# Gain and shift of each layer's last normalisation, spread over the partitions by sixteen products inside the expert loop

## The chip, the cores and the metric

The kernel runs on one core of a Trainium2 chip. The metric is the time of one execution on the device in microseconds (us). A core has TensorE (PE, with a row of its own for weight loads, PEld), VectorE (DVE), ScalarE (ACT), GpSimd (POOL), SyncE (SP) and 16 DMA engines. All memories named below are SBUF tiles, except `ps`, the eight PSUM banks of 128 × 512 f32.

## The reference

A trunk of two layers over 512 tokens of width 1024. Each layer has a mixer, a cross attention into 256 memory tokens and a mixture of 32 experts (two for each token), and after each of the three comes a layer normalisation:

```python
for l in range(DEPTH):                                   # DEPTH = 2
    x = layer_norm(ALPHA * x + mixer(x), ln_g[l, 0], ln_b[l, 0])
    xa = memory_cross_attn(x, mem, ...)
    x = layer_norm(ALPHA * x + xa, ln_g[l, 1], ln_b[l, 1])
    ff = hierarchical_moe(x, ...)    # silu(x @ w1[e]) * (x @ w3[e]) @ w2[e], gated
    x = layer_norm(ALPHA * x + ff, ln_g[l, 2], ln_b[l, 2])
# layer_norm(x, g, b) = (x - mean) * rsqrt(var + eps) * g + b, over the last axis
```

## The kernel before

Tokens lie on the partitions in four tiles of 128 (`xs`, 128 × 4 × 1024). The normalisation of such a tile needs the gain and the shift, 1024 values each, on all 128 partitions: the tile `gb` (128 × 2 × 1024, one plane for each). `load_gb(site)` (L2110) fills it by two DMAs from POOL's queue, each of which reads one row of `ln_g` or `ln_b` 128 times (512 KB each). `site` counts the normalisations: 3l, 3l+1 and 3l+2 in layer l. For site 3l+2, the one after the experts, it is called at the second pair of the expert loop.

The expert loop takes the 32 experts in 16 pairs (`PAIRS`), 64 slots for each expert, so 128 gathered rows for a pair. For pair p:

- POOL gathers the rows of pair p into `xg[p % 2]` (a tile of `area_b`) by an indirect DMA (L2148). It runs two pairs ahead, and the gather of pair p waits until TensorE has turned the rows of pair p−2 (L1139).
- SyncE loads six tiles of 2 MB a pair (`load_moe`, L686; in the first and the last pair as halves, L693, or columns, L703): w1 and w3 of either expert, and w2 of both. The tiles go round through seven slots in layer 0 and eight in layer 1 (`ring`, `area_x`, `area_kv`), and each load waits until TensorE has finished with what its slot held. The order of the loads and of the slots is fixed in `place_tiles`.
- TensorE computes the hidden products of the first expert (`hidden`, L1170, and L1160 in the first and last pair), brings half of the results of pair p−1 back to the tokens (L1241, L1242), then does the second expert's hidden products, turns the hidden rows (L1181), turns the gathered rows of pair p+1 (L1139) into bank BX, the other half of the results of pair p−1, and the output products (L1210, L1197).
- ScalarE applies SiLU to either hidden result (L1475) and copies the turned rows out of the banks (L1467, L1479); VectorE multiplies, subtracts and adds into `xs`.

Two loads of the next layer lie inside the loop of layer 0: at pair 3 a tile of `wk_x` with two key pieces on TensorE (L922, `loop_piece`), at pair 8 one of `wv_x` with two value pieces (L940). They use bank BX too. At pair 0 TensorE computes the gate table (L1107), which VectorE copies (L1964 to L1967, `take_gates`) and then signals as `gate_ready`.

`schedule()` decides which PSUM bank each job uses and in which turn: `begin` makes TensorE wait until the turn before has been drained from that bank. Each engine's program is written in the order in which it runs; nothing is reordered. The part of `work` at `work[:, 0, 0:128]` holds one-hot tables of the router until the gate table is done.

VectorE waits for `gb` before the first tile of a normalisation (L1632) and reads it in L1637 and L1647.

Of the kernel before, what the change touches and what calls it, by code (L numbers as in the profile page):

```python
# [8 lines left out]
P = 128  # L9
# [6 lines left out]
HALF = 512  # L16
# [54 lines left out]
V_SLOT, ROUTER_PAIR = 2, 5  # L71
ROUTER_PARTS = GROUPS + 1
HALVED = (0, PAIRS - 1)
MID_FILLS = (3, 2)
# [4 lines left out]
def schedule():  # L79
# [5 lines left out]
    def job_at(b, *name):  # L85
        jobs[name] = (b, uses[b])
        uses[b] += 1
# [54 lines left out]
    def moe_jobs(l):  # L142
# [9 lines left out]
        for p in range(PAIRS):  # L152
# [4 lines left out]
            if extra:  # L157
                job_at(BX, extra, 1, LOOP_TILE[extra], 1)
            if p == 0:
                job_at(BC0, "gate_table", l)  # L160
            else:
                chunk_jobs(p - 1, range(4))
# [222 lines left out]
def trunk(nc, x, mem, w_in_even, w_pool, pool_scale, ln_v_g, ln_v_b, w_spatial, b_spatial,  # L385
# [6 lines left out]
    with ExitStack() as ctx:  # L392
# [100 lines left out]
        wr_shift = flat[:, D:D + KD * NROUTE].rearrange("p (k n) -> p k n", k=KD)  # L493
        ln_rows = work[0:2 * KD, 1, HALF:HALF + P]
        ln_cols = area_b[:, 4096:4096 + 2 * KD]
        gain_sum, shift_sum = area_e[:, 2560 - NROUTE:2560], area_b[:, 4160 - NROUTE:4160]
# [65 lines left out]
        gb_landed = sem("gb_landed")  # L562
        router_landed = sem("router_landed")
        fold_ready = sem("fold_ready")
        ln_rows_landed = sem("ln_rows_landed")
# [188 lines left out]
        def _(pe):  # L754
# [178 lines left out]
            def loop_piece(what, n):  # L933
                (key_piece if what == "k" else value_piece)(1, LOOP_TILE[what], n)

            def value_piece(l, c, m):
                w = weights("v", l, c)
                dst, done = begin("v", l, c, m)
                for k in range(KD):
                    mm = pe.matmul(dst, memt[:, k, m * P:(m + 1) * P], w[:, k, :], start=(k == 0), stop=(k == KD - 1))  # L940
                mm.then_inc(done, 1)
# [302 lines left out]
            def experts(l):  # L1244
# [3 lines left out]
                for p in range(PAIRS):  # L1248
# [5 lines left out]
                    if extra:  # L1254
                        loop_piece(extra, 1)
                    if p:
                        back_to_tokens(at_, p - 1, range(4))
# [67 lines left out]
        def _(act):  # L1325
# [161 lines left out]
            def experts(l):  # L1487
# [3 lines left out]
                for p in range(PAIRS):  # L1491
# [4 lines left out]
                    if extra:  # L1496
                        loop_piece(extra, 1)
                    silu(at_, p, 1, (p, 0))
                    keep_turned(at_, p, 0)
# [59 lines left out]
        def _(dve):  # L1559
# [58 lines left out]
            def layer_norm(site, residual, ahead=False, between=lambda t: None, beside=None):  # L1618
# [9 lines left out]
                def centre(t, begun):  # L1628
                    pieces, norm = begun
                    turn = (norm - 1) % 2  # L1630
                    if t == 0:
                        dve.wait_ge(gb_landed, 32 * (site + 1))  # L1632

# [459 lines left out]
        def _(pool):  # L2093
# [57 lines left out]
            def experts(l):  # L2151
                for p in range(PAIRS):
# [5 lines left out]
                    if p == 1:  # L2158
                        load_gb(3 * l + 2)
                    if p == ROUTER_PAIR and l + 1 < DEPTH:  # L2160
# [85 lines left out]
```

## Time and profile before

| | us |
|---|---|
| median of three executions | 1678.22 (1671.43 to 1682.95) |
| the profiled execution | 1672.82 |
| its span, first to last instruction | 1671.0 |
| TensorE busy | 1568.9 (94%) |
| VectorE busy | 704.6 (42%) |
| ScalarE busy | 340.1 (20%) |
| POOL busy | 91.3 (5%) |
| expert loop of layer 0, of layer 1 | about 335 to 829, about 1177 to 1655 |

The span is the time from the first to the last instruction of one profiled execution; 1.8 us lie around it. A busy share is an average over stages with different bounds. The chain of waits follows the work that ended last back from the end, at each step to what released it. A stretch ("window") gives for a part of the span how long an engine was busy, the clock that TensorE was granted (1.00 is 2.4 GHz, 0.50 is 1.2 GHz), the mean busy share of the 16 DMA engines and what they moved. "To landing" is the time from the issue of a DMA to its completion, with the time that it stood in the queue. The f32 products appear as two records each in the trace; transposes as one.

### The profile page before, as it was taken

What the parts mean: (1) busy time and instruction counts of PE and PEld (TensorE: products, weight loads), DVE (VectorE), ACT (ScalarE), POOL (GpSimd) and SP (SyncE); (2) the same over time, 40 slices, a digit from 0 to 9 for tenths busy, and PEclk for the clock granted to TensorE, in tenths of its full rate; (3) what the DMA queues carried; (4) which work ended last, traced back from release to release, by engine and by line L of the source; (5) the groups of instructions that cost most, each with busy time, mean ns of one, the idle gap of its engine ahead of it and who ended that gap; (6) DMA issues with size and microseconds to landing.
All of it is one profiled execution on the core that took longest, in us unless ns stands there. A gap on an engine that the chain in (4) does not pass through costs nothing.

```text
span 1671.0 us, 18261 instructions
## 1 busy us (share of the span) xinstructions
PE 1568.9 (94%) x7506; PEld 930.1 (56%) x7506; DVE 704.6 (42%) x1163; ACT 340.1 (20%) x532; POOL 91.3 (5%) x123
## 2 busy tenths in 40 slices
PE   8999999999999999899999999998699998989994
PEld 6879876844534334334478878867344343433432
DVE  4756345633233223233565266257333332323336
ACT  4234342111111111111231212331111111111110
POOL 3000000010100000000000001001100000000000
PEclk9999999999999999999999999999799999999998
DMA  9225411699999999999932222135799999999993
GB/s 312 84 94 177 151 51 65 272 383 419 367 427 427 421 425 427 426 429 423 351 138 91 99 101 71 56 131 232 300 421 428 426 425 428 427 426 427 426 421 137
DMA packets 74485, 490.52 MB, mean 294 GB/s; under 512 B 7536, under 2 KB 7648, under 8 KB 47776
## 3 DMA queue, kind: packets, MB, share of 16 engines
q1 hardware_dynamic: 65840, 468.73, 68.8%
q0 software_dynamic: 8560, 20.56, 3.5%
q8 instruction: 64, 1.05, 0.3%
q14 instruction: 21, 0.17, 0.0%
HBM read 491.36 MB, written 6.29 MB: 298 GB/s over the span
## 4 chain that ended last, share of the span: by engine, by line
PE 75%; DMA 20%; issue 2%; DVE 2%; ACT 1%; SPq 0%; POOL 0%; DVEq 0%; POOLq 0%
PE ps L788 28%; PE ps L1170 17%; DMA ring<-in_w_dram 11%; PE ps L1210 7%; DMA area_x<-in_w_dram 6%; PE ps L1160 3%; PE ps L1241 2%; PE ps L1242 2%; PE ps L1003 2%; PE ps L1038 2%; PE ps L940 2%; PE ps L1139 2%; PE ps L859 1%; PE ps L817 1%; PE ps L1197 1%
## 5 line engine op out<-in xcount | busy, mean ns | idle before, releaser
L1170 PE MATMUL ps<-ring,area_b 128*64 128x512 f32 x1424 | 401.0, 601 | 27.8 <-DMA ring<-in_w_dram 17.9
L1170 PEld LDWEIGHTS ps<-ring,area_b 128*64 128x64 f32 x1424 | 130.2, 138 | 225.3 <-issue 225.3
L1980 DVE TENSOR_TENSOR area_a<-area_a,ps 64x512 f32<-64x512 f32 x64 | 69.3, 1082 | 413.4 <-ACT area_a L1475 413.2
L1210 PE MATMUL ps<-ring,area_a 128*64 128x512 f32 x736 | 198.4, 595 | 0.0
L2000 DVE TENSOR_TENSOR xs<-xs,ps 128x512 f32<-128x512 f32 x240 | 151.2, 683 | 28.1 <-PE ps L1242 26.4
L1615 DVE TENSOR_TENSOR w_lo<-ring,w_hi 128x2048 fp32r<-128x2048 f32 x50 | 112.2, 2288 | 101.5 <-ACT w_hi L1357 101.5
L1475 ACT ACTIVATE area_a<-ps 64x512 f32<-64x512 f32 x64 | 37.8, 591 | 509.5 <-PE ps L1170 455.9
L1987 DVE SCALAR_TENSOR_TENSOR y_lo<-ps,gate_of,y_hi 128x512 fp32r<-128x512 f32 x64 | 48.1, 751 | 199.3 <-ACT y_hi L1484 199.3
L1170 PE MATMUL ps<-area_x,area_b 128*64 128x512 f32 x272 | 120.1, 594 | 3.0 <-DMA ring<-in_w_dram 3.0
L1210 PEld LDWEIGHTS ps<-ring,area_a 128*64 128x64 f32 x736 | 60.9, 137 | 95.9 <-issue 95.9
L1241 PE MATMUL ps<-y_hi,selector 128*128 128x512 f32 x256 | 110.5, 431 | 3.1 <-DVE y_lo L1987 3.1
L1357 ACT ACTIVATE w_hi<-ring 128x2048 fp32r<-128x2048 f32 x50 | 93.1, 1915 | 84.8 <-PE ps L788 79.2
L1242 PE MATMUL ps<-y_lo,selector 128*128 128x512 f32 x256 | 100.8, 394 | 0.0
L1484 ACT ACTIVATE y_hi<-ps,gate_of 128x512 fp32r<-128x512 f32 x64 | 44.0, 687 | 229.4 <-PE ps L1210 195.6
L788 PE MATMUL ps<-x_hi,w_hi 128*128 128x512 f32 x320 | 79.3, 390 | 1.2 <-issue 1.2
L788 PE MATMUL ps<-x_lo,w_hi 128*128 128x512 f32 x320 | 79.0, 389 | 0.0
L788 PE MATMUL ps<-x_hi,w_lo 128*128 128x512 f32 x320 | 79.0, 389 | 0.0
L2148 POOL DMA_INDIRECT area_b<-x_rows,from_row x32 | 32.2, 1007 | 744.9 <-PE ps L1139 719.0
L1241 PEld LDWEIGHTS ps<-y_hi,selector 128*128 128x128 f32 x256 | 48.1, 188 | 38.8 <-issue 24.6
L788 PEld LDWEIGHTS ps<-x_hi,w_hi 128*128 128x128 f32 x320 | 59.9, 188 | 13.7 <-issue 1.4
L788 PEld LDWEIGHTS ps<-x_hi,w_lo 128*128 128x128 f32 x320 | 60.1, 188 | 12.5
L788 PEld LDWEIGHTS ps<-x_lo,w_hi 128*128 128x128 f32 x320 | 60.1, 188 | 12.5
(260 smaller groups left out, 1952.3 us busy)
## 6 DMA issues: line engine op xcount, KB each, us to landing
ring<-in_w_dram SPq DMA_DIRECT2D x135, 2048.0 KB, 22.8
area_x<-in_w_dram SPq DMA_DIRECT2D x23, 2048.0 KB, 22.5
ring<-in_w_dram SPq DMA_DIRECT2D x36, 1024.0 KB, 12.2
area_kv<-in_w_dram SPq DMA_DIRECT2D x10, 2048.0 KB, 24.5
ring<-in_w_in_odd_dram SPq DMA_DIRECT2D x6, 2048.0 KB, 9.2
ring<-in_wk_x_dram SPq DMA_DIRECT2D x4, 2048.0 KB, 8.1
ring<-in_wv_x_dram SPq DMA_DIRECT2D x4, 2048.0 KB, 11.7
ring<-in_wq_x_dram SPq DMA_DIRECT2D x4, 2048.0 KB, 8.1
```

What stands on the lines that cost most here:

```text
L788: mm = pe.matmul(dst, stationary, moving, start=(n == 0 and i == 0), stop=(n == 2 and k == KD - 1))
L1160: mm = pe.matmul(dst[half * SLOTS:(half + 1) * SLOTS, :], xgt[:, k, b * SLOTS:(b + 1) * SLOTS], w[:, half * 2048 + k % 4 * HID:half * 2048 ...
L1170: mm = pe.matmul(dst[half * SLOTS:(half + 1) * SLOTS, :], xgt[:, k, b * SLOTS:(b + 1) * SLOTS], w[half][:, k * HID:(k + 1) * HID], start=( ...
L1210: mm = pe.matmul(dst[b * SLOTS:(b + 1) * SLOTS, :], hidt[b][:, q, :], w[b][:, q * D + h * HALF:q * D + (h + 1) * HALF], start=(q == 0), st ...
L1241: pe.matmul(dst, stationary, y_hi[:, h, :], start=True, stop=False)
L1242: pe.matmul(dst, stationary, y_lo[:, h, :], start=False, stop=True).then_inc(*at_.fills("C", p, n))
L1357: act.activation(w_hi[number % 2][:, ks, :], tile_view(slot, KD)[:, ks, :], ACT.Copy).then_inc(w_hi_set, 1)
L1484: act.activation(y_hi[:, h, :], ps[:, Y_BANKS[h], :], ACT.Copy, scale=gate_column(at_, p)).then_inc(at_.y_hi_set, 1)
L1615: dve.tensor_tensor(w_lo[number % 2][:, ks, :], tile_view(slot, KD)[:, ks, :], w_hi[number % 2][:, ks, :].bitcast(F32), ALU.subtract).then ...
L1980: dve.tensor_tensor(hid[b].rearrange("s (q p) -> s p q", q=4), silu_sb.rearrange("s (p q) -> s p q", q=4), ps[SLOTS:P, H_BANKS[b], :].rear ...
L1987: dve.scalar_tensor_tensor(out=y_lo[:, h, :], in0=ps[:, Y_BANKS[h], :], scalar=gate_column(at_, p), in1=y_hi[:, h, :].bitcast(F32), op0=AL ...
L2000: add = dve.tensor_tensor(acc, acc, chunk, ALU.add)
```

## The change

The site 3l+2 no longer uses `load_gb`. At pair 1 POOL waits for the gate table and for `gate_ready`, and then loads gain and shift as 16 rows of 128 values (two DMAs of 4 KB) into `end_rows`, that is `work[0:16, 0, 0:128]`. In each of the pairs 2 to 5 TensorE computes four products into one turn of bank BX (`spread`): the stationary operand is one column of the identity, repeated 128 times (16 × 128), and the moving operand is `end_rows` (16 × 128), so each product puts one of the 16 rows on all 128 partitions. ScalarE copies the 512 columns into a quarter of `gb`. The last normalisation waits for the four copies; the other sites still use `load_gb`, with a new count.

```diff
@@ -70,6 +70,7 @@
 LOOP_TILE = {"k": 1, "v": 0}
 V_SLOT, ROUTER_PAIR = 2, 5
 ROUTER_PARTS = GROUPS + 1
+SPREAD_AT = 2
 HALVED = (0, PAIRS - 1)
 MID_FILLS = (3, 2)
 END = PAIRS - 1
@@ -156,6 +157,8 @@
             job_at(BHA, "H", l, p, 0)
             if extra:
                 job_at(BX, extra, 1, LOOP_TILE[extra], 1)
+            if SPREAD_AT <= p < SPREAD_AT + 4:
+                job_at(BX, "spread", l, p - SPREAD_AT)
             if p == 0:
                 job_at(BC0, "gate_table", l)
             else:
@@ -492,6 +495,7 @@
         wr_gain = area_e[:, 2064 + TT * NROUTE:2064 + (TT + KD) * NROUTE].rearrange("p (k n) -> p k n", k=KD)
         wr_shift = flat[:, D:D + KD * NROUTE].rearrange("p (k n) -> p k n", k=KD)
         ln_rows = work[0:2 * KD, 1, HALF:HALF + P]
+        end_rows = work[0:2 * KD, 0, 0:P]
         ln_cols = area_b[:, 4096:4096 + 2 * KD]
         gain_sum, shift_sum = area_e[:, 2560 - NROUTE:2560], area_b[:, 4160 - NROUTE:4160]
         oh, prod = (small(2 * TT * EXPERTS).rearrange("p (t c e) -> p t c e", t=TT, c=2) for _ in range(2))
@@ -561,6 +565,7 @@
         rows_landed = sem("rows_landed")
         gb_landed = sem("gb_landed")
         router_landed = sem("router_landed")
+        end_rows_landed = sem("end_rows_landed")
         fold_ready = sem("fold_ready")
         ln_rows_landed = sem("ln_rows_landed")
         gather_begun = sem("gather_begun")
@@ -933,6 +938,16 @@
             def loop_piece(what, n):
                 (key_piece if what == "k" else value_piece)(1, LOOP_TILE[what], n)
 
+            def spread(l, n):
+                if n == 0:
+                    pe.wait_ge(end_rows_landed, 32 * (l + 1))
+                dst, done = begin("spread", l, n)
+                for q in range(4):
+                    r = 4 * n + q
+                    mm = pe.matmul(dst[:, q * P:(q + 1) * P], ident[0:2 * KD, r:r + 1].broadcast_to([2 * KD, P]), end_rows,
+                                   start=True, stop=True)
+                mm.then_inc(done, 1)
+
             def value_piece(l, c, m):
                 w = weights("v", l, c)
                 dst, done = begin("v", l, c, m)
@@ -1253,6 +1268,8 @@
                     hidden(at_, p, 0, tile_of)
                     if extra:
                         loop_piece(extra, 1)
+                    if SPREAD_AT <= p < SPREAD_AT + 4:
+                        spread(l, p - SPREAD_AT)
                     if p:
                         back_to_tokens(at_, p - 1, range(4))
                     hidden(at_, p, 1, tile_of)
@@ -1495,6 +1512,9 @@
                     silu(at_, p, 0, (p - 1, 1) if p else None)
                     if extra:
                         loop_piece(extra, 1)
+                    if SPREAD_AT <= p < SPREAD_AT + 4:
+                        n = p - SPREAD_AT
+                        drain(("spread", l, n), gb[:, n // 2, n % 2 * HALF:(n % 2 + 1) * HALF], bank("spread", l, n))
                     silu(at_, p, 1, (p, 0))
                     keep_turned(at_, p, 0)
                     if p + 1 < PAIRS:
@@ -1629,7 +1649,11 @@
                     pieces, norm = begun
                     turn = (norm - 1) % 2
                     if t == 0:
-                        dve.wait_ge(gb_landed, 32 * (site + 1))
+                        if site % 3 == 2:
+                            for n in range(4):
+                                wait_drained(dve, "spread", site // 3, n)
+                        else:
+                            dve.wait_ge(gb_landed, 32 * (site // 3 * 2 + site % 3 + 1))
 
                     width = D // len(pieces)
                     for n, piece in enumerate(pieces):
@@ -2156,7 +2180,11 @@
                     if p == 0:
                         pool.sem_inc(gather_begun, 1)
                     if p == 1:
-                        load_gb(3 * l + 2)
+                        wait_filled(pool, "gate_table", l)
+                        pool.wait_ge(gate_ready, l + 1)
+                        for n, v in enumerate((ln_g, ln_b)):
+                            pool.dma_start(end_rows[n * KD:(n + 1) * KD, :], v[l, 2].rearrange("(k p) -> k p", p=P))\
+                                .then_inc(end_rows_landed, 16)
                     if p == ROUTER_PAIR and l + 1 < DEPTH:
                         load_router(l + 1)
                         load_biases(l + 1)
```

The change moves instructions on three engines. POOL, at the beginning of the expert loop of layer 0 (`area_b<-x_rows` is a gather); before:

```order
L2148 DMA area_b<-x_rows,from_row 128x1024 [waits rows_known,x_stored]
L2148 DMA area_b<-x_rows,from_row 128x1024
L2121 DMA gb<-in_ln_g_dram 128x1024 [waits x_ready]
L2121 DMA gb<-in_ln_b_dram 128x1024
L2148 DMA area_b<-x_rows,from_row 128x1024 [waits bank_filled0] x4
```

The same place now:

```order
L2172 DMA area_b<-x_rows,from_row 128x1024 [waits rows_known,x_stored]
L2172 DMA area_b<-x_rows,from_row 128x1024
L2186 DMA work<-in_ln_g_dram 8x128 [waits gate_ready,bank_filled6]
L2186 DMA work<-in_ln_b_dram 8x128
L2172 DMA area_b<-x_rows,from_row 128x1024 [waits bank_filled0] x4
```

The two broadcasts have become two loads of 8 × 128, and the third gather now stands behind a wait for the gate table (bank 6) and `gate_ready`.

TensorE, pair 2 of layer 0, between the hidden products of the first expert and the way back to the tokens of pair 1; before:

```order
L1170 MATMUL ps<-area_x,area_b 64x512
L1170 MATMUL ps<-ring,area_b 64x512
L1241 MATMUL ps<-y_hi,selector_60 128x512 [waits bank_drained6,bank_drained4,sel_set]
L1242 MATMUL ps<-y_lo,selector_60 128x512
L1241 MATMUL ps<-y_hi,selector_60 128x512 [waits bank_drained7,bank_drained4]
```

and now:

```order
L1185 MATMUL ps<-area_x,area_b 64x512
L1185 MATMUL ps<-ring,area_b 64x512
L947 MATMUL ps<-work,ident 128x128 [waits bank_drained0,end_rows_landed]
L947 MATMUL ps<-work,ident 128x128 x3
L1256 MATMUL ps<-y_hi,selector_60 128x512 [waits bank_drained6,bank_drained4,sel_set]
L1257 MATMUL ps<-y_lo,selector_60 128x512
```

Four products stand between the two; in pair 3 they stand behind both key pieces.

ScalarE, pair 2 of layer 0 (`area_a<-ps 64x512` is SiLU, `area_b<-ps` the gathered rows); before:

```order
L1475 ACTIVATE area_a<-ps 64x512 [waits bank_drained3,bank_filled2]
L1475 ACTIVATE area_a<-ps 64x512 [waits bank_drained2,bank_filled3]
L1479 ACTIVATE area_a<-ps 128x256 [waits bank_filled1]
L1467 ACTIVATE area_b<-ps 128x512 [waits bank_filled0] x2
L1479 ACTIVATE area_a<-ps 128x256 [waits bank_filled1]
```

and now:

```order
L1492 ACTIVATE area_a<-ps 64x512 [waits bank_drained3,bank_filled2]
L1345 ACTIVATE gb<-ps 128x512 [waits bank_filled0]
L1492 ACTIVATE area_a<-ps 64x512 [waits bank_drained2,bank_filled3]
L1496 ACTIVATE area_a<-ps 128x256 [waits bank_filled1]
L1484 ACTIVATE area_b<-ps 128x512 [waits bank_filled0] x2
```

The copy into `gb` stands between the two SiLUs of its pair.

## Rows read from the trace of the kernel before

**Rows 1.** The page, the chain that ended last: shares of the span by engine.
```profile
PE 75%; DMA 20%; issue 2%; DVE 2%; ACT 1%; SPq 0%; POOL 0%; DVEq 0%; POOLq 0%
```

**Rows 2.** Stretches: us, POOL busy, granted clock, busy share of the DMA engines, GB/s.
```profile
343.00:443.00 100.00, 8.68 (x11) 0.97 1.01 409
443.00:448.00 5.00, 0.00 (x0) 1.00 0.61 197
448.00:800.00 352.00, 9.98 (x10) 0.99 1.01 426
1177.00:1185.40 8.40, 3.17 (x4) 0.50 0.89 334
1188.00:1191.00 3.00, 1.04 (x1) 0.50 0.00 0
1191.00:1193.00 2.00, 0.01 (x1) 0.88 0.44 115
1196.00:1610.00 414.00, 12.87 (x13) 1.00 1.01 426
```

**Rows 3.** Waits of SyncE, 400 to 447 us: us in total, times, longest.
```profile
SPq L686 <- PE ps L922: 20.4, 1, 20.4
```

**Rows 4.** DMA issues at 445.37, 599.65, 1193.57, 1243.26 and 1259.20: KB, us to landing.
```profile
ring<-in_w_dram SPq DMA_DIRECT2D x1, 2048.0 KB, 7.9
...
ring<-in_w_dram SPq DMA_DIRECT2D x1, 2048.0 KB, 10.0
...
ring<-in_w_dram SPq DMA_DIRECT2D x1, 2048.0 KB, 7.6
...
area_kv<-in_w_dram SPq DMA_DIRECT2D x1, 2048.0 KB, 10.2
...
ring<-in_w_dram SPq DMA_DIRECT2D x1, 2048.0 KB, 14.6
```

**Rows 5.** The chain of waits in order of time: start us, us, what.
```profile
335.38 3.69 DMA area_b<-x_rows,from_row
...
438.24 7.11 PE ps L922 x32
...
1176.92 8.50 DMA area_b<-x_rows,from_row
```

**Rows 6.** Timeline of POOL and VectorE: start us, us, engine, line, instruction [idle before].
```profile
357.89 0.17 DVE L1967 CAST token_of<-from_row 128x10 f32<-128x10 int32 x1
...
1179.88 0.60 POOL L2121 DMA_DIRECT2D gb<-in_ln_b_dram  x1
1189.96 1.05 POOL L2148 DMA_INDIRECT area_b<-x_rows,from_row  x1 [9.48 <-issue]
...
1206.60 0.17 DVE L1967 CAST token_of<-from_row 128x10 f32<-128x10 int32 x1
...
1235.48 0.99 POOL L2148 DMA_INDIRECT area_b<-x_rows,from_row  x1 [25.43 <-PE ps L1139]
1262.39 0.99 POOL L2148 DMA_INDIRECT area_b<-x_rows,from_row  x1 [25.91 <-PE ps L1139]
```

**Rows 7.** Line L2148, the gathers of the whole span: us to landing.
```profile
DMA to landing us min/median/max: 3.4/10.7/13.7
```

**Rows 8.** Chain, then timeline of TensorE and ScalarE: products, transposes, a handover, a drain.
```profile
72.09 3.81 PE ps L951 x32
...
386.62 0.65 PE ps L1139 x4
...
358.81 1.12 PE L1139 MATMUL ps<-ident,area_b 128*128 128x128 f32 x4 [0.69 <-ACT area_b L1467]
...
413.18 0.59 ACT L1475 ACTIVATE area_a<-ps 64x512 f32<-64x512 f32 x1 [8.47 <-PE ps L1170]
...
415.61 0.60 ACT L1467 ACTIVATE area_b<-ps 128x512 f32<-128x512 f32 x1 [0.81 <-PE ps L1139]
```

**Rows 9.** Waits for DMA, 500 to 560 us: us in total, times, longest.
```profile
PE ps L1170 <- DMA ring<-in_w_dram: 2.7, 2, 2.2
```

## The prediction

> **What bounds the kernel now.** I read the chain of waits first [rows 1]. It gives TensorE 75% of the span and DMA 20%, so some stretches have one bound and some the other. The change lies in the two expert loops, so I cut those out by stretches [rows 2]. In layer 0 the DMA engines are full from 343 to 443 us, are busy only 0.61 of the time in 443 to 448 (197 GB/s), and then stand at share 1.01 and 426 GB/s to 800. In layer 1 they stand still at 1188 to 1191, reach 115 GB/s until 1193, and are full (426 GB/s) from 1196 to 1610. A stream that never pauses ends when its start plus its bytes say so. Hence in each layer **the end of the expert loop is set by the moment at which the stream starts after its last pause, and by the bytes that lie behind that moment.** Bytes ahead of the pause only make the pause longer.
>
> What ends each pause is TensorE. In layer 0 SyncE waits 20.4 us for the key product of L922 [rows 3], whose last piece ends at 445.35 [rows 5], and issues the next tile at 445.37; it lands 7.9 us later [rows 4]. In layer 1 it issues at 1193.57, once half of the first hidden product is done. Back from these moments the chain is TensorE alone, to the first gathered rows: they were issued at 335.38 and at 1176.92 and landed after 3.69 and 8.50 us [rows 5].
>
> **Part 1: the two broadcasts go (1.05 MB per layer).** In layer 1 POOL issues the second of them at 1179.88 [rows 6], and the engines stand still from 1188; in layer 0 they follow the second gather directly, a hundred us ahead of the pause. So both are over before the stream restarts. 1.05 MB at 426 GB/s, the rate of the full stream, is 2.46 us of DMA per layer, and I count it as nothing at its own place: the queue runs dry that much sooner and waits for the same release. Two small gains remain. In layer 0 the first tile after the pause took 7.9 us, against 7.6 us for the first in layer 1, which found standing engines [rows 4]: 0.3 us was queueing, and I take −0.3 (bounds 0 and −0.3). In layer 1 the engines moved 8.4 × 334 = 2.81 MB [rows 2] until the first rows were there; the tile issued beside them (2.10 MB) and the two gathers (0.23 MB each, part 4) make 2.56. So up to 0.25 MB of broadcast went ahead, 0.6 us. But both broadcasts stood behind the gathers in the same queue, so I take a third, −0.2 (bounds 0 and −0.6). The outer bound for the gather is the 3.69 us of layer 0, with no tile beside it: 4.8 us less. I refuse it as likely, because 3.69 plus one tile, 2.10 MB / 426 = 4.9 us, already gives 8.6, which is about what was measured.
>
> **Part 2: TensorE gets 16 products of 16 rows by 128 columns per layer,** four in each of the pairs 2 to 5. The nearest row is the 128 × 128 f32 product of L951: 16 products ran as 32 records in 3.81 us [rows 8], 238 ns each. That they read 16 rows and not 128 should not shorten the streaming of 128 columns. The lower bound is four transposes in 0.65 us [rows 8], 162 ns each. So one `spread` is 0.95 us (0.65 to 0.95), and 3.8 us per layer. Which of the four count? In layer 0 pair 2 comes before the key pieces of pair 3, whose last one releases the stream: +0.95. The `spread` of pair 3 stands behind both key pieces, and those of pairs 4 and 5 later still. It also has to wait for ScalarE to drain the key piece from the same bank; the same handover between the transposes costs 0.69 us [rows 8]. TensorE is then late by 4 × 0.95 + 0.69 = 4.5 us. What hides it is the queue: the thinnest place after the restart is 599.65, with 10.0 us to landing [rows 4], 4.9 us of it the tile's own, so 5.1 us of work lay ahead. By then waits for tiles of 2.7 us between 500 and 560 us [rows 9] have taken up more than half of the delay. In layer 1 all four come after the restart. The tile issued at 1243.26 took 10.2 us and that of 1259.20 took 14.6 [rows 4], and the first `spread` lies between them. A pair takes TensorE 26.9 us (POOL's gathers, released by its transposes, at 1235.48 and 1262.39 [rows 6]), and its 12.6 MB take the DMA 29.6, so 0.95 us more per pair never empties the queue. If that cover were gone, they would cost 3.8 us more in layer 1 and 3.5 in layer 0.
>
> A page of the Trainium skill puts the start-to-start distance of 128-column matmuls at N ÷ 2.4 GHz plus about 2.5 ns, 55.6 ns, at full clock ("TensorE: Matmul & The Clock Gate", Wait — 56ns, not 53.3ns?). By it an estimate of 16 such products would be 0.9 us and a `spread` 0.2, and the sum 0.7 us lower. The row of L951 has 3.81 us for 16 f32 products; the trace decides.
>
> **Part 3: ScalarE gets four drains of 128 × 512 per layer,** 0.60 us each as for the gathered rows [rows 8]. Each comes after the first SiLU of a pair; the second had an idle time of 8.47 us ahead of it [rows 8]. Bank BX is next needed by the transposes of the following pair, a whole hidden product later. Nothing is delayed: 0. If ScalarE had no idle time there, each would cost 0.6 us.
>
> **Part 4: POOL waits for the gate table.** Before, POOL went on to the third gather at 1189.96 in layer 1 [rows 6]. Now it stands until the table is copied, at 358.1 and 1206.8 [rows 6], issues two DMAs of 4 KB (0.6 us each, as for the broadcast) and then the gather: about 359.4 and 1208.1. Queued behind it on POOL are only the later gathers. The third set is wanted by the transposes at 386.62 [rows 8] and, in layer 1, by those that end before 1235.48 [rows 6]. The slowest gather took 13.7 us [rows 7], so it lands by 373 and 1222: over 10 us of room, no stall. The new rows are wanted a pair later still. But in layer 1 this gather moved in the pause, 2 × 115 = 0.23 MB [rows 2], and now it moves in the full stream: 0.23 MB / 426 GB/s = +0.54 us (bounds 0 and 0.54). In layer 0 both places lie ahead of the pause: 0. If the gather came too late, TensorE would stand for the difference.
>
> **Part 5: VectorE** waits four times for `spread` instead of once for `gb_landed` ahead of the last normalisation. All are met 300 us before: 0. A wait that is only just released costs 0.69 [rows 8], which is the upper bound.
>
> **The sum:** layer 0 +0.95 − 0.3 = +0.65; layer 1 −0.2 + 0.54 = +0.34; together +1.0 us. The profiled execution took 1672.82 us with a span of 1671.0; the changed one should take 1673.8 with a span of 1672.0. That execution is 5.4 us below the median of 1678.22, within the spread of 1671.43 to 1682.95; the same +1.0 on the median gives **1679.2 us**.
>
> **Rivals.**
> *The megabyte counts.* If the released bytes shorten the full stream after all (because the pauses are not real, or fast engines run ahead of slow ones), each layer gains 2.46 us: 1679.2 − 4.9 = 1674.3. For it speaks that the engines were full over most of both loops; against it the pause in each layer behind the broadcasts [rows 2]. Chance 0.10.
> *The first gather of layer 1 is freed.* Its 8.50 us become 3.69, the restart is 4.8 us earlier, and 4.6 of that are beyond what I took: 1674.6. For it speaks that both broadcasts were issued 2.4 to 3 us after it and well before it landed; against it the addition above. Chance 0.08. The Trainium skill says that each DMA engine goes round between its queues by packets ("DMA: Bandwidth & Descriptors", Queues, rings and completion order). By that rule the broadcasts take turns from the tile and never from the gathers ahead of them; no row shows the turns themselves.
> *The products are not hidden* (slower). All 32 sit on the path if TensorE's lateness reaches the end, which needs the queue to run empty, that is a lateness above 5.1 us at 599.65, or above 5.3 us at 1243.26: then +3.5 in layer 0 and +3.8 in layer 1, 1679.2 + 7.3 = 1686.5. For it speaks the thin queue in the first pairs of layer 1; against it the growth of the landing times from 10.2 to 14.6 us there [rows 4]. Chance 0.08.
> *My forecast,* a change of 0 to +3 us: 0.70. The remaining 0.04 is for a stall that I don't see.
>
> **How the numbers follow.** 1% is 17 us, about what a measurement of this kernel can tell from no change. None of the cases reaches it; only the unseen stall would. So within 1% 0.92, faster 0.03, slower 0.05. For the range I take the outer rivals, 1674.3 and 1686.5, and around each some of the spread of the runs before (−7 and +5 about their median), by half: 1670 to 1689.
>
> **What would show it.** In the changed profile: L947 with 32 products (64 records) near 119 ns apart; the key release in layer 0 about 0.95 us later than 445.37, counted from the first gather; a pause of DMA in 441 to 448 longer than before; the third gather of layer 1 near 1208; in the pause of layer 1 no bytes at all between about 1186 and 1194; landing times after 1243 growing as before; no wait of TensorE for `area_b<-x_rows` in pair 1. The prediction fails if SyncE's waits in the first pairs of layer 1 show the queue empty, if the first gather of layer 1 lands in under 7 us, or if ScalarE's drain makes the second SiLU late.

## The result, and the profile after

| | before | after |
|---|---|---|
| time, median | 1678.10 us | 1685.37 us |
| lowest to highest of 20 runs | 1671.36 to 1687.56 | 1682.04 to 1695.68 |
| span of the profiled execution | 1671.0 us | 1682.6 us |

The ratio of the times is 1.0047, with a 95% interval of 1.0032 to 1.0061 (the ratios here and below are worked out from all executions of both kernels and can lie up to 0.2% from the ratio of the two medians), so the changed kernel is 5 to 10 us slower. That is within 1% and inside the range of the prediction (1670 to 1689), but the sum had been +1.0 us, and 7.3 us were measured between the medians. The span of the profiled execution grew by 11.6 us. So most of the loss is in no term of the sum, and the first question is where it lies.

By the shares of the chain nothing has changed its bound (compare [rows 1]):

```profile
PE 74%; DMA 21%; issue 2%; DVE 2%; ACT 1%; SPq 0%; POOL 0%; DVEq 0%; POOLq 0%
```

and the stream is as full as it was behind its two restarts (columns as in [rows 2], last the DMA share and GB/s):

```profile
448.00:800.00 352.00, 338.47 (x1577) 145.11 (x1578) 108.28 (x155) 53.96 (x100) 9.99 (x10) 1.00 1.01 425
...
1207.00:1620.00 413.00, 393.87 (x1918) 169.06 (x1914) 126.50 (x183) 63.31 (x118) 14.97 (x16) 0.99 1.01 426
```

The chain of waits of the changed kernel in order of time shows where the time went (start us, us, what):

```profile
335.31 3.47 DMA area_b<-x_rows,from_row
...
403.88 1.08 PE ps L947 x8
...
424.99 7.10 PE ps L927 x32
432.10 7.02 PE ps L1185 x32
439.11 7.12 PE ps L927 x32
...
815.11 5.30 PE ps L1242 x24
...
827.78 0.23 PE ps L1257
828.01 5.56 issue
833.57 8.49 PE ps L955 x16
...
986.40 34.51 PE ps L793 x144
...
1178.87 7.84 DMA x_rows<-xs
1187.54 8.51 DMA area_b<-x_rows,from_row
...
1260.49 1.08 PE ps L947 x8
...
1650.08 5.30 PE ps L1242 x24
```

The same chain of the kernel before, at the places that differ (two of its rows are in [rows 5]):

```profile
813.81 5.30 PE ps L1227 x24
...
826.50 0.24 PE ps L1242
826.74 6.87 PE ps L940 x16
...
978.00 32.93 PE ps L788 x144
...
1168.87 7.22 DMA x_rows<-xs
...
1638.58 5.30 PE ps L1227 x24
```

Read as differences between neighbouring rows, the 11.6 us split up as follows:

| stretch | before | after | difference |
|---|---|---|---|
| issue of layer 0's first gather to the end of its expert loop (x24) | 478.43 | 479.80 | +1.37 |
| end of that loop to the value products (L940, now L955) | 12.93 | 18.46 | +5.53 |
| those 16 products | 6.87 | 8.49 | +1.62 |
| the block of 144 products of L788 (now L793) | 32.93 | 34.51 | +1.58 |
| write of `x_rows` in layer 1 | 7.22 | 7.84 | +0.62 |
| issue of layer 1's first gather to the end of its expert loop | 461.66 | 462.54 | +0.88 |

**The two expert loops, in which every edit lies, lost 2.25 us together. The largest loss, 5.53 + 1.62 = 7.15 us, is at a place that the diff doesn't touch.** It is the first product behind the `If(count > 0)` that closes `experts` in layer 0: TensorE sends the last products of L1257, then issues nothing for 5.56 us, and no data wait stands behind it (the row says "issue"). The timeline of TensorE shows the same gap:

```profile
827.62 0.39 PE L1257 MATMUL ps<-y_lo,selector 128*128 128x512 f32 x1
833.57 8.49 PE L955 MATMUL ps<-ring,area_e 128*128 128x512 f32 x16 [5.56 <-issue]
```

Before, the first of these products followed the last of the loop at once:

```profile
826.34 0.40 PE L1242 MATMUL ps<-y_lo,selector 128*128 128x512 f32 x1
826.58 7.03 PE L940 MATMUL ps<-ring,area_e 128*128 128x512 f32 x16
```

The 16 products themselves take 8.49 instead of 6.87 us because the granted clock is down after the pause. The stretches of the changed kernel (columns as in [rows 2]) have it at 1.00 of 2.4 GHz up to 828, and at 0.64 as a mean of the two levels just behind the gap:

```profile
820.00:828.00 8.00, 6.43 (x26) 3.33 (x24) 6.65 (x12) 0.69 (x1) 0.00 (x0) 1.00 0.99 359
828.00:833.50 5.50, 0.01 (x1) 0.00 (x0) 5.30 (x12) 3.71 (x2) 1.67 (x2) 0.95 0.80 296
833.50:837.50 4.00, 3.93 (x6) 1.80 (x7) 3.90 (x7) 0.00 (x0) 0.99 (x1) 0.64 0.04 13
837.50:842.50 5.00, 5.00 (x17) 2.45 (x16) 4.89 (x8) 0.40 (x1) 0.99 (x1) 1.00 0.00 0
```

The two loop rows are single executions and mostly within what executions differ by. From the first gather's issue the loop of layer 0 took 478.2 to 479.7 us in before and in e1, e3, e6 and e10 below, and 477.1 to 480.3 in the changed kernel and in e2, e4 and e12, which compute the same spread in the same pairs. The two differences of +1.58 and +0.62 are not the change's. The block of 144 takes 32.9 us in some profiled executions and 34.5 in others, whichever kernel it is (34.51 in e6 below, which adds nothing to the kernel before, and 32.90 in e12, which has the change in full). The write of `x_rows` took between 7.0 and 8.3 us.

What the queues of the DMA engines did in those microseconds gives a first hint. The profile calls the queue q8 an instruction queue; over the whole span it makes 64 transfers, 1.05 MB together, so 16.4 KB each. Between 828 and 842 us (the queue rows of that stretch: transfers, MB, share) the changed kernel has two of them,

```profile
q8 instruction: 2, 0.03, 1.0%
```

and the kernel before has one:

```profile
q8 instruction: 1, 0.02, 0.5%
```

Their moments say more than their number. The first of the two in the changed kernel lies within the gap of 828.01 to 833.57, in 830.80 to 830.90:

```profile
q8 instruction: 1, 0.02, 68.8%
```

The second starts in 834.1 to 834.2, when the products run again, so it is not what TensorE waited for. The kernel before has its one in 829.7 to 829.8, about as far behind the loop, while its products run without a gap.

### The profile page after: what moved, and what is told of

Its sections match the earlier page's. It is cut to its first block, busy times and chain, and to the rows that moved or that the text cites. A ratio compares the mean times of both kernels' runs of the same rounds, so it can differ in the third digit from the quotient of the medians.

```text
span 1682.6 us, 18405 instructions
## 1 busy us (share of the span) xinstructions
PE 1579.4 (94%) x7570; PEld 939.4 (56%) x7570; DVE 704.6 (42%) x1163; ACT 344.9 (20%) x540; POOL 91.6 (5%) x123
## 3 DMA queue, kind: packets, MB, share of 16 engines
q8 instruction: 64, 1.05, 0.3%
## 4 chain that ended last, share of the span: by engine, by line
PE 74%; DMA 21%; issue 2%; DVE 2%; ACT 1%; SPq 0%; POOL 0%; DVEq 0%; POOLq 0%
PE ps L793 28%; PE ps L1185 17%; DMA ring<-in_w_dram 14%; PE ps L1225 7%; DMA area_x<-in_w_dram 5%; PE ps L1175 3%; PE ps L1256 2%; PE ps L1257 2%; PE ps L955 2%; PE ps L1018 2%; PE ps L1053 2%; PE ps L1154 1%; PE ps L864 1%; PE ps L822 1%; DMA x_rows<-xs 1%
## 5 line engine op out<-in xcount | busy, mean ns | idle before, releaser
L1185 PE MATMUL ps<-area_x,area_b 128*64 128x512 f32 x272 | 123.5, 608 | 3.6 <-DMA ring<-in_w_dram 3.6
L1257 PE MATMUL ps<-y_lo,selector 128*128 128x512 f32 x256 | 100.7, 393 | 0.0
L793 PE MATMUL ps<-x_hi,w_hi 128*128 128x512 f32 x320 | 79.3, 390 | 1.2 <-issue 1.2
L793 PE MATMUL ps<-x_lo,w_hi 128*128 128x512 f32 x320 | 79.0, 389 | 0.0
L793 PE MATMUL ps<-x_hi,w_lo 128*128 128x512 f32 x320 | 79.0, 389 | 0.0
L793 PEld LDWEIGHTS ps<-x_hi,w_hi 128*128 128x128 f32 x320 | 59.9, 188 | 13.8 <-issue 1.4
L793 PEld LDWEIGHTS ps<-x_hi,w_lo 128*128 128x128 f32 x320 | 60.1, 188 | 12.5
L793 PEld LDWEIGHTS ps<-x_lo,w_hi 128*128 128x128 f32 x320 | 60.1, 188 | 12.5
```

The source lines that it names most:

```text
L793: mm = pe.matmul(dst, stationary, moving, start=(n == 0 and i == 0), stop=(n == 2 and k == KD - 1))
L1185: mm = pe.matmul(dst[half * SLOTS:(half + 1) * SLOTS, :], xgt[:, k, b * SLOTS:(b + 1) * SLOTS], w[half][:, k * HID:(k + 1) * HID], start=( ...
L1257: pe.matmul(dst, stationary, y_lo[:, h, :], start=False, stop=True).then_inc(*at_.fills("C", p, n))
```

## The experiments

Theory (F): the stall is the price of a taken branch (a jump that is carried out) whose target stands unluckily in TensorE's stream of instructions. The change adds 16 products ahead of the branch, so that branch and target move down the stream; what the products compute plays no part. Rival (S): the stall belongs to the change itself, through the bank that `spread` uses, its drain by ScalarE, or the later release of the stream. Rival (O): the overflow code itself is slow to pass in both kernels.

**e1: the kernel before, with 64 instructions that never run.** They stand inside the `If`, so the branch stays where it is, and its target and what follows move.

```diff
                 with pe.If(count > 0):
+                    for _ in range(64 if l == 0 else 0):
+                        pe.sem_inc(pad, 1)
```

> The kernel before, with 64 semaphore instructions of TensorE added inside the body that it branches over at the end of the expert loop of layer 0. They are never executed. In the changed kernel TensorE stands 5.56 us between the loop of layer 0 and the value product (828.01 to 833.57, put down to issue); in the kernel before it stands 0. Theory code: what lies behind the branch has moved 64 instructions further than the code that is already fetched; then this kernel stands there 4 to 7 us too, and is otherwise the kernel before (median +4 to +7 us). Theory data: the wait belongs to the new data path (the copies into gb, the loads of 16 rows, semaphores); then this kernel stands 0 there and its time is that of before within 1 us.

Measured: 1684.80 us against 1681.55, ratio 1.0041 (1.0017 to 1.0066). TensorE's timeline in e1:

```profile
831.08 8.89 PE L941 MATMUL ps<-ring,area_e 128*128 128x512 f32 x16 [5.58 <-issue]
```

Nothing of the change is in this kernel, and the 64 instructions are never executed; the gap of 5.58 us is there, with two instruction transfers between 828 and 842 us. S is refuted as the only cause.

**e2: the changed kernel, with 192 increments of a semaphore more ahead of the branch** (32 after each of the pairs 9 to 14 of layer 0; nobody waits for the semaphore).

```diff
                     (end_out if p == END else expert_out)(at_, p, tile_of)
+                    for _ in range(32 if l == 0 and 9 <= p < 15 else 0):
+                        pe.sem_inc(pad, 1)
```

> The changed kernel, with 192 semaphore instructions of TensorE executed in pairs 9 to 14 of layer 0 (32 a pair), where it waits for tiles, so that with the 64 of the four spreads the code in front of the branch is 256 instructions longer than before. Theory code: fetches come in blocks of 256 instructions, the branch stands in its block where it stood before the change, and the 5.56 us are gone: about 1680 us, 5 us below the changed kernel. If the padding costs more than TensorE's idle time there, part of that comes back as later tiles. Theory data: the 5.56 us stay.

Measured: 1678.42 us against 1681.55 for the kernel before, ratio 0.9991 (0.9970 to 1.0012). The gap is gone, though the whole change is in:

```profile
827.45 7.03 PE L956 MATMUL ps<-ring,area_e 128*128 128x512 f32 x16
```

So more instructions take the stall away that fewer brought: what counts is the place, not the number.

**e3 and e4: both kernels without the overflow code.** On all five engines the wait for `more_known`, the load of the count and the `If` are replaced by `if False:`, so what would run for overflowing experts is left out.

```diff
-                pe.wait_ge(more_known, l + 1)
-                count = pe.value_load(more[0:1, 0:1], min_val=0, max_val=MORE_BLOCKS - 1)
-                with pe.If(count > 0):
+                if False:
```

> The kernel before without the part behind the branches on all engines (the overflow blocks of the experts, which these inputs do not need; that part of the computation is left out). Both theories: no wait at the end of layer 0, since it had none; time as before or up to 2 us less for the register load and the branch.

> The changed kernel without the part behind the branches (the overflow blocks are left out of the computation, as in e3). Theory code: the 5.56 us are gone, and against e3 it is slower only by what the change costs on the way: +1.2 in layer 0 (first spread), about +0.9 in layer 1, 1 to 3 us in all. Theory data: the 5.56 us stay, and against e3 it is 7 us slower.

Measured: before 1681.10 us (ratio 0.9995, 0.9971 to 1.0018), after 1681.93 us (ratio 1.0002, 0.9981 to 1.0023). Both have no gap. And no instruction transfer stands where the other kernels have one about 3 us behind the loop: the next one comes in 846.5 to 847.0 in e3 and in 835.5 to 835.6 in e4. Two things follow. In the kernel before the branch cost nothing that can be measured, so O is refuted. And without a branch the change costs 0.8 us by the medians, which the intervals don't separate from nothing, and which is where the sum of the prediction (+1.0) lay.

**e5: the kernel before, with 68 increments ahead of the branch.** By my count the 16 products of layer 0 come to about as many instructions: 32 matmuls and 32 weight loads by the records of L947, and some waits. So branch and target stand about where they stand in the changed kernel.

```diff
                     (end_out if p == END else expert_out)(at_, p, tile_of)
+                    for _ in range(17 if l == 0 and 9 <= p < 13 else 0):
+                        pe.sem_inc(pad, 1)
```

> The kernel before, with 68 increments of a semaphore that nobody waits for on TensorE in layer 0 (17 after each of the pairs 9 to 12), about as many instructions as the 16 products of layer 0 take there (16 x 2 matmul records, 16 x 2 weight loads, a few waits). Theory (what matters is where the branch stands in TensorE's instructions, not what the change computes): TensorE stands for about 5.5 us at the branch over the overflow code, as in the changed kernel, then runs its 16 value products in about 8.5 instead of 6.9 us, and the time is 5 to 8 us above before (ratio 1.003 to 1.005), though nothing of the change is in it. Rival (the stall belongs to the spread, its bank or its drain): no stall, ratio 0.999 to 1.001.

Measured: 1686.08 us against 1678.38, ratio 1.0045 (1.0025 to 1.0065), where the change has 1.0047. The chain of waits of e5:

```profile
336.24 8.73 DMA area_b<-x_rows,from_row
...
819.68 5.30 PE ps L1228 x24
...
832.57 5.56 issue
838.13 9.09 PE ps L941 x16
```

**So 68 empty instructions cost what the whole change costs.** The first row of e5 shows something else by accident: in this execution the first gather of layer 0 took 8.73 us instead of 3.69, the key product released the stream at 450.74 instead of 445.37 (+5.4), and the loop ended at 819.68 instead of 813.81 (+5.9). From the release to the end it is 368.94 us here and 368.44 before. That is the first part of the prediction, seen without an edit: the moment of the restart sets the end. e12 below shows it the other way round. Its TensorE program is that of the changed kernel, but its key product released the stream 108.05 us after the first gather's issue instead of 110.94, mostly because in pair 0 the granted clock was 1.00 from 361 to 366 us instead of 0.57, and its loop ended 477.09 us after that issue instead of 479.80.

**e9, e10 and e11: how the stall depends on the place.** The same padding with 132 (22 after each of the pairs 9 to 14), 198 (33) and 324 (54) increments, one execution each (1693.10, 1676.76 and 1712.98 us, against 1681.61 in one execution of the kernel before).

> The kernel before with 132 unused semaphore increments on TensorE in layer 0 (22 after each of the pairs 9 to 14). e5 had the stall at +68; e2, whose place is about +68 + 192 = +260, had none. Theory A (the stall depends on where the branch's target stands within blocks of 256 instructions, so it comes and goes with a period of 256): either outcome here, and together with +198 it finds how wide the stalling positions are; where there is a stall it is 5 to 6 us. Theory B (any shift of 64 or more stalls, and e2 was free of it for another reason): a stall of 5 to 6 us here.

> The kernel before with 198 such increments (33 after each of the pairs 9 to 14). Theory A: as for +132, stall or none, nothing between; the stalling positions are one connected stretch between +1 and +255. Theory B: a stall of 5 to 6 us.

> The kernel before with 324 such increments (54 after each of the pairs 9 to 14), which is +68 and one block of 256 more. Theory A (period of 256): the same stall of 5 to 6 us as at +68. Theory B' (padding of 192 or more takes the stall away whatever the position): no stall. The increments themselves cost at most 1 to 3 us, in pairs bound by the stream.

TensorE's first value product in e9, then in e10:

```profile
836.45 9.58 PE L941 MATMUL ps<-ring,area_e 128*128 128x512 f32 x16 [4.25 <-issue]
```

```profile
827.59 7.03 PE L941 MATMUL ps<-ring,area_e 128*128 128x512 f32 x16
```

And the chain of e11:

```profile
783.22 4.11 issue
...
817.34 4.04 issue
...
843.82 5.30 PE ps L1228 x24
...
856.51 0.23 PE ps L1243
856.74 6.06 issue
```

| instructions ahead of the branch, against the kernel before | wait at the branch | instruction transfers in 14 us |
|---|---|---|
| 0 (before) | none | 1 |
| about 68 (after) | 5.56 us | 2 |
| 68 (e5) | 5.56 us | 2 |
| 132 (e9) | 4.25 us | 2 |
| 198 (e10) | none | 1 |
| about 260 (e2: change and 192) | none | 1 |
| 324 (e11) | 6.06 us | 2 |

None, stall, stall, none, none, stall: the stall comes back at 68 + 256, which is one block of instructions more, and is absent at 198 and 260. Theory B (any larger shift stalls) is refuted by e10, B' (a long padding takes it away) by e11. The 14 us are 828 to 842, in e11 853 to 867 since everything is later there. The Trainium skill says that instructions are fetched in sequence in blocks of 16 KiB, 256 instructions, and that a taken branch whose target lies outside the fetched blocks waits for a fetch ("Runtime: NRT & Kernel Launch", Instruction fetch mechanics). The trace agrees in the size of a transfer (16.4 KB), in their number (64 blocks of 256 are 16,384, and TensorE has 7570 matmul and 7570 weight-load records and some waits, which fits a queue of its own) and in the period (0 and 260 without, 68 and 324 with). It also shows what the stall ends with: in each of the six kernels that have it, the first product starts 2.7 to 2.8 us after a transfer inside the gap has begun. That holds for e9 too, whose stall is the shortest because its transfer came sooner, in 833.7 to 833.8, 1.5 us into the gap instead of 2.8 or more:

```profile
q8 instruction: 1, 0.02, 68.8%
```

Which instruction stood at which address was not seen, and where exactly between 0 and 64, and between 132 and 198, the stall begins and ends stays open.

One expectation of e11 missed by far. It had put the increments at 1 to 3 us in all; the loop ended 30 us later. 54 of them in a row hold TensorE for the 4.04 us of the row at 817.34, 75 ns each, and a pair then takes it 34 us, as the distance of such rows says (783.22 and 817.34), which is above the 29.6 us of the DMA. About 3 us of that are the clock, granted at 0.50 from 787.3 to 791.5, behind one such wait: the 32 products of L1171 there took 9.96 us instead of 6.87. At 33 a pair (e10) the loop ended at 814.86, within 1.1 us of before: there the stream hid them.

**e6: the kernel before without the two broadcasts.** The last normalisation of each layer uses the gain and shift of the one before it.

```diff
-                        dve.wait_ge(gb_landed, 32 * (site + 1))
+                        if site % 3 < 2:
+                            dve.wait_ge(gb_landed, 32 * (site // 3 * 2 + site % 3 + 1))
...
-                    if p == 1:
-                        load_gb(3 * l + 2)
```

> The kernel before without the two broadcasts of each layer's last scale and shift; the last normalisation of a layer uses the gain and shift of the one before it (that part of the computation is changed). Nothing is added to TensorE, so its instructions keep their places. Theory (bytes ahead of the pause count nothing): 0 to -0.5 us per layer, ratio 0.9990 to 1.0005; the first gather of layer 1 still lands after 8 to 8.6 us. Rival 1 (the megabyte counts): -2.46 us per layer, -4.9 together, ratio 0.997. Rival 2 (the gather is freed): it lands after about 3.7 us, -4.8 us.

Measured: 1677.44 us against 1678.38, ratio 0.9994 (0.9974 to 1.0014). The 4.9 us of the rival (0.9971) lie just outside the interval. The first gather of layer 1 is not freed either:

```profile
1181.10 8.40 DMA area_b<-x_rows,from_row
```

8.40 us without a byte of broadcast behind it, against 8.50 with both [rows 5]. **2.1 MB less traffic brought nothing that can be measured, and left the gather where it was.**

**e7: the same two broadcasts, behind the restart of the stream** (pair 9 instead of pair 1).

```diff
-                    if p == 1:
+                    if p == 9:
                         load_gb(3 * l + 2)
```

> The kernel before with the same two broadcasts of each layer issued in pair 9 instead of pair 1, so that their 1.05 MB stand behind the moment at which the stream restarts. Theory (only bytes behind the pause count): +2.46 us per layer, 1.05 MB at 426 GB/s, so +4.9 together, ratio 1.003, seen as a later end of each expert loop. Rival (the place of the bytes is indifferent, since the stream is full over most of the loop anyway): 0, ratio 0.999 to 1.001.

Measured: 1681.17 us, ratio 1.0015 (0.9994 to 1.0037), an interval that holds both expectations. The profile leans to the theory and doesn't settle the size. From the key release (444.50) to the end of the loop of layer 0 (815.26) it is 370.76 us, where before, e1, e3, e5, e6, e9 and e10 have 368.3 to 369.5. In layer 1, from the first tile after the pause (1195.44) to the end (1643.37), it is 447.93, where before, e1, e3, e5, e9, e10 and e11, which have that layer unchanged, lie between 445.0 and 447.0 (e9), and e6, which has no broadcast at all, at 447.2. That is 1.3 to 2.5 and 0.7 to 2.9 us, against 2.46 worked out from 1.05 MB at 426 GB/s. But e2, which has no such bytes, took 371.10 us in layer 0, more than e7, and its 192 increments don't explain that, as e10 with 198 has 369.5. So an execution can be that late without them. The sign fits in both layers; that bytes behind the restart count fully is not shown. That the same bytes ahead of it count nothing rests on e6.

**e8: the change with the spread in pairs 9 to 12, padded as e2.** This was to be a version that keeps the early key release and has no stall.

```diff
-SPREAD_AT = 2
+SPREAD_AT = 9
...
-                    if p == 1:
+                    if p == 6:
```

> The changed kernel with the products of the spread in pairs 9 to 12 instead of 2 to 5 and the two short loads issued in pair 6 instead of 1, and with 192 unused semaphore increments on TensorE in layer 0 as in e2, which took the stall at the branch away. Theory: the key product releases the stream 1.1 us earlier than in the changed kernel (as in before), the third gather of layer 1 is back in the pause (-0.5), and there is no stall at the branch: 1.6 us below e2, that is 1 to 2 us below before, ratio 0.9985 to 1.000. Rival (the late products or the short loads in the full stream cost what they saved): ratio 1.000 to 1.002.

Measured: 1678.42 us, ratio 0.9997 (0.9977 to 1.0017), not to be told from before or from e2. The release came earlier, as expected (108.76 us after the first gather's issue, against 110.94 in the changed kernel), though not by the edit alone: the products of pair 0 ran at another clock in the two executions, and e12, which keeps the spread in pair 2, has 108.05. From there to the end of the loop it took 370.25 us against 368.86. What was saved came back later in the loop. The padding may be a part of it, since e2 has 371.1 there; this was not settled. No version that does the whole computation beats the kernel before by more than its interval.

**e12: the change with its two short loads behind the third gather** (pair 2 instead of pair 1), one execution (1680.73 us, against 1681.61 in one of the kernel before).

> The changed kernel with the two short loads of the new rows issued behind the third gather (in pair 2) instead of ahead of it. TensorE's instructions are untouched. Theory: the third gather of layer 1 is issued about 1.5 us after the second and lands in the pause again, which saves 0.54 us of the loop of layer 1 (from the first gather's issue to the end of the loop 462.0 instead of 462.5), and the stall of 5.6 us at the branch stays. Rival (the bytes of the third gather count nothing): 462.5.

The timeline of POOL in the changed kernel, and then in e12:

```profile
1187.54 1.09 POOL L2172 DMA_INDIRECT area_b<-x_rows,from_row  x1 [7.50 <-DMA x_rows<-xs]
...
1217.81 0.57 POOL L2186 DMA_DIRECT2D work<-in_ln_g_dram  x1 [27.88 <-DVEq L1993]
1218.37 0.55 POOL L2186 DMA_DIRECT2D work<-in_ln_b_dram  x1
1219.22 1.03 POOL L2172 DMA_INDIRECT area_b<-x_rows,from_row  x1 [0.30 <-issue]
```

```profile
1184.84 1.08 POOL L2172 DMA_INDIRECT area_b<-x_rows,from_row  x1 [7.54 <-DMA x_rows<-xs]
...
1197.12 0.99 POOL L2172 DMA_INDIRECT area_b<-x_rows,from_row  x1 [9.89 <-PE ps L1154]
```

The third gather is back in the pause, 12.3 us after the first instead of 31.7. The loop of layer 1 took 461.57 us, against 462.54 in the changed kernel: −0.97 where −0.54 was expected. Kernels that have the layer 1 of before range from 461.7 to 464.0, so this difference shows neither the sign nor the size; only the place of the gather is shown. The stall stayed, 5.55 us.

## Why the prediction was right and where it was not

**The end is set by the restart: held.** Shown by the late gather of e5 (release +5.4, end +5.9), by the early release of e12 (2.9 us sooner than in the changed kernel, end 2.7 us sooner) and by e6 (bytes ahead: nothing that can be measured). That the bytes behind it count is only supported: e7 has +1.3 to +2.5 and +0.7 to +2.9 us, with executions that differ by as much without such bytes.

**Part 1, the broadcasts: nothing, held; its two small gains, not seen.** The first tile after the pause took 8.6 us, not 7.6: 8.4 to 8.9 in the kernels with the early spread, and 7.4 to 8.1 in those without, so in place of −0.3 it came 0.7 us later than before; why is open. The first gather of layer 1 took 8.51 us against 8.50, so −0.2 was 0.

**Part 2, the spread: the mechanism held, its size was 0.13 off.** Each takes TensorE 1.08 us from its start to the start of the next product, not 0.95; perhaps a long row of products such as L951 hides more of the end of each, which no run here separates. The key release came 110.94 us after the first gather's issue, before 109.99: +0.95, of which the quicker landing of the gather (3.47 instead of 3.69) gave 0.2 back. The two executions compare fairly here only because both had a low clock in pair 0 (0.56 and 0.57 from 361 to 366 us); with full clock there, e12 has 108.05 with the same products. The products themselves, beside those of [rows 8], in the groups of the changed kernel (count, busy us, mean ns, idle before):

```profile
L947 PE MATMUL ps<-work,ident 16*128 16x128 f32 x64 | 9.2, 283 | 0.7 <-ACT area_kv L1345 0.7
```

All 64 records are there, and the wait of 0.7 is the handover from ScalarE, for which 0.69 had been taken. A product of 16 rows is no cheaper than one of 128: 1.08 us for four, where 16 of L951 have 3.81. By the Trainium skill ("TensorE: Matmul & The Clock Gate", Wait — 56ns, not 53.3ns?), four products of 128 columns would take an estimated 0.2 us at full clock. For these f32 products the trace has five times that. The stretch 443 to 448 moved less than in [rows 2], as the later restart wants:

```profile
443.00:448.00 5.00, 4.31 (x24) 3.46 (x23) 0.00 (x0) 0.60 (x1) 0.00 (x0) 1.00 0.41 111
```

The other seven were hidden: the loops grew by 1.37 and 0.88 us, and not by the 7.3 of the rival.

**Part 3, the drains: nothing, held.** They run at 600 ns and wait only for their own products:

```profile
L1345 ACT ACTIVATE gb<-ps 128x512 f32<-128x512 f32 x8 | 4.8, 600 | 4.6 <-PE ps L947 4.6
```

**Part 4, POOL: the place held.** The third gather was issued 31.7 us after the first, 31.2 foretold (1208.1 − 1176.9), and no byte moved between 1198 and 1204:

```profile
1198.00:1201.00 3.00, 3.00 (x10) 1.39 (x12) 0.00 (x0) 1.88 (x2) 0.00 (x0) 0.50 0.00 0
1201.00:1204.00 3.00, 3.00 (x14) 0.86 (x12) 0.00 (x0) 0.00 (x0) 0.00 (x0) 0.90 0.00 0
```

Its price is not shown: the loop of layer 1 came to +0.88 with everything in it, +0.34 foretold, and both are within what executions differ by (461.7 to 464.0 us where that layer is unchanged).

**Part 5, VectorE: nothing, held.** No wait of the last normalisation for `spread` shows in the chain.

**The sum is the step that failed.** "Layer 0 +0.65 ... layer 1 +0.34; together +1.0 us" adds up the work of the change, and left out where it pushes the instructions behind it. The expert loops came to +2.25 in the profiled pair, and to +0.8 by the medians of e3 and e4. What was not in the sum is 5.53 us of stall and 1.62 us of half clock at the branch, which 68 empty instructions reproduce. The prediction had this only as "a stall that I don't see", at a chance of 0.04. The +7.3 us lie outside the 0 to +3 that the forecast itself allowed. The time fell into the range by luck: a rival of another kind (products not hidden, 1686.5) had widened it upwards, and the mechanism was not foreseen.

**The three named rivals are refuted.** The megabyte counts: e6. The first gather of layer 1 is freed: 8.51 us, and 8.40 with no broadcast at all. Products not hidden: the loops grew by 2.25 us, not by 8.

## What to carry to other kernels

Where instructions are added ahead of a branch, ask of the trace not only what they cost but what the engine does behind the branch: a few dozen more can turn a free jump into 5.6 us of standing and 1.6 us of half clock, and a few dozen others can undo it. So before a change to such a kernel is judged slower by less than 1%, pad it with empty instructions (here 192 on one engine) and time it again, and look in the chain of waits for a long "issue" at the branch. And where a stream has a pause, ask for each byte whether it lies ahead of the pause or behind it: ahead, 2.1 MB in all cost nothing that could be measured; behind, they should cost their time at the full rate, which the runs support but don't show.

## What the runs showed that I had not expected

- A jump over code that doesn't run costs nothing or 4.25 to 6.06 us of TensorE by its place in the stream alone, and 0, 68, 132, 198, 260 and 324 instructions agree with a period of 256. 64 instructions that are never executed (e1) suffice.
- The stall ended 2.7 to 2.8 us after a transfer of 16.4 KB of instructions had begun, in all six kernels that have it.
- After 5.56 us of standing the next 16 products took 8.49 us instead of 6.87; after other such gaps 8.89 (e1), 9.09 (e5), 9.58 (e9), 9.80 (e11) and 10.05 (e12).
- An empty increment of a semaphore holds TensorE 75 ns (4.04 us for 54 in e11).
- The first gather of layer 0 landed after 3.4 to 3.7 us in twelve of the profiled executions and after 8.7 and 8.9 in two (e5, e9), where the loop ended 5.0 and 4.9 us later, counted from the gather's issue.
- Whether the granted clock was 1.00 or about 0.56 behind pair 0's first products moved the end of the whole loop of layer 0 by 2 to 3 us (e12 against the changed kernel).
